# Down-projection weight blocks that hold two contraction rows of both experts of a pair

## The edit

Each of the two down blocks of a pair now holds two contraction rows of both experts, in the form that gate and up blocks have. The down product runs block by block, each time over both output halves, and reports the first block read after its part. The last pair is treated like the others; its separate second-half loads and their semaphore are gone.

```diff
             def expert_read(l, p, i):
-                if i in (0, 2):
-                    sp.wait_ge(first_read, 2 * PAIRS * l + 2 * p + i // 2 + 1)
+                if i in (0, 2, 4):
+                    sp.wait_ge(first_read, 3 * PAIRS * l + 3 * p + i // 2 + 1)
                 else:
                     full(sp, (("gate", p) if i == 1 else ("up", p) if i == 3 else ("down", p, 1), l))
...
-                        if i < 4:
-                            lo = KD // 2 * (i % 2)
-                            sp.dma_start(slot_space(slot).rearrange("p (j k n) -> p j k n", j=2, k=KD // 2),
-                                         w[l, 2 * p:2 * p + 2, :, lo:lo + KD // 2, :].rearrange("j p k n -> p j k n"))\
-                                .then_inc(slot_landed[slot], 16)
-                        else:
-                            n = KF // parts
-                            sp.dma_start(slot_space(slot).rearrange("p (k n) -> p k n", k=KF)[:, 0:n, :],
-                                         w[l, 2 * p + i - 4, :, 0:n, :]).then_inc(slot_landed[slot], 16)
-                for j in range(2):
-                    slot = weights["expert", l, PAIRS - 1, 4 + j][0]
-                    sp.dma_start(slot_space(slot).rearrange("p (k n) -> p k n", k=KF)[:, KF // 2:KF, :],
-                                 w_down[l, 2 * PAIRS - 2 + j, :, KF // 2:KF, :]).then_inc(last_half, 16)
+                        k = w.shape[3] // 2
+                        lo = k * (i % 2)
+                        sp.dma_start(slot_space(slot).rearrange("p (j k n) -> p j k n", j=2, k=k),
+                                     w[l, 2 * p:2 * p + 2, :, lo:lo + k, :].rearrange("j p k n -> p j k n")).then_inc(slot_landed[slot], 16)
...
                 def down(p):
-                    w = [landed(("expert", l, p, 4 + j)).rearrange("p (k n) -> p k n", k=KF) for j in range(2)]
                     taken(pe, (("turn", p), l))
-                    for part in range(2 if p == PAIRS - 1 else 1):
-                        ks = range(2 * part, 2 * part + 2) if p == PAIRS - 1 else range(KF)
-                        if part == 1:
-                            pe.wait_ge(last_half, 32 * (l + 1))
+                    for part in range(2):
+                        w = landed(("expert", l, p, 4 + part)).rearrange("p (j k n) -> p j k n", j=2, k=KF // 2)
                         for half in range(2):
                             key = (("down", p, half), l)
                             bank = begin(key) if part == 0 else ps[banks[key][0]]
-                            for k in ks:
+                            for i in range(KF // 2):
+                                k = KF // 2 * part + i
                                 for g in range(4):
                                     j, b = g % 2, (g // 2 + turned(p)) % 2
                                     c = j * PLACES + b * SLOTS
                                     mm = pe.matmul(bank[32 * g:32 * g + 32, :], hidT[:, k, c:c + SLOTS],
-                                                   w[j][:, k, half * 512:(half + 1) * 512], start=(k == 0), stop=(k == KF - 1))
-                            if ks[-1] == KF - 1:
+                                                   w[:, j, i, half * 512:(half + 1) * 512], start=(k == 0), stop=(k == KF - 1))
+                            if part == 1:
                                 done(key, mm)
+                        if part == 0:
+                            mm.then_inc(first_read, 1)
```

More of the change, by code:

```diff
@@ L407, in build @@
         y_out, kv_out, m0_clear, eps_set = sem("y_out"), sem("kv_out"), sem("m0_clear"), sem("eps_set")
-        first_read, last_half = sem("first_read"), sem("last_half")
+        first_read = sem("first_read")
         sum_step = sem("sum_step")
@@ L565, in _ @@
                 for p in range(PAIRS):
-                    parts = 2 if p == PAIRS - 1 else 1
                     for i, w in enumerate(blocks):
```

## The computation

```python
def _moe(h, w_router, b_router, w_gate, w_up, w_down):
    ...
    hid = jax.nn.silu(jnp.einsum('nd,edf->nef', xt, w_gate)) * jnp.einsum('nd,edf->nef', xt, w_up)
    hid = hid * gates.astype(hid.dtype)[..., None]
    y = jnp.einsum('nef,efd->nd', hid, w_down)      # f = 512, d = 1024, e = 16, float32
```

## Where the time went without the edit

| What the profile shows | value |
|---|---|
| profiled execution, its own time | 802.08 us |
| its span | 800.3 us |
| mean granted clock of TensorE | 0.993 |
| TensorE matmuls busy | 761.7 us (95%) |
| VectorE busy | 329.3 us (41%) |
| ScalarE busy | 158.1 us (20%) |
| main DMA queue: packets, MB | 48080, 285.30 |
| idle of TensorE ahead of gate and up (L1099), ended by a load of w_e_up | 3.7 us |
| median from issue to landing of a down block in `ring` | 22.2 us |

### Its profile

How to read it: one execution, slowest core, us unless ns; L and a number is a source line. 1 busy time by engine, 2 the same in 40 slices (tenths; PEclk the granted TensorE clock), 3 DMA queues, 4 the chain that set the end, 5 groups by cost and what they waited for, 6 DMA issues and landing times.

```text
span 800.3 us, 10926 instructions
## 1 busy us (share of the span) xinstructions
PE 761.7 (95%) x4685; PEld 403.4 (50%) x4691; DVE 329.3 (41%) x534; ACT 158.1 (20%) x355; POOL 56.6 (7%) x69
## 2 busy tenths in 40 slices
PE   3899999989999999999889999999999999999997
PEld 2364547866534434444234646688753443444423
DVE  0379467513422331223218965782332223212323
ACT  2202125401412002020003111261131201202001
POOL 0040060100200000000000003300010000000000
PEclk9999999989999999999999999999999999999999
DMA  8999809997999999999999880579969999999993
GB/s 351 397 381 379 352 7 387 405 373 315 425 422 425 423 421 424 427 418 424 422 403 410 311 317 0 190 292 394 379 245 405 428 425 420 424 427 418 424 422 154
DMA packets 49857, 289.41 MB, mean 362 GB/s; under 512 B 3400, under 2 KB 5760, under 8 KB 23696
## 3 DMA queue, kind: packets, MB, share of 16 engines
q1 hardware_dynamic: 48080, 285.30, 87.7%
q0 software_dynamic: 1488, 3.31, 1.2%
q10 hardware_dynamic: 240, 0.08, 0.0%
HBM read 286.31 MB, written 2.37 MB: 361 GB/s over the span
## 4 chain that ended last, share of the span: by engine, by line
PE 77%; DMA 15%; DVE 3%; issue 2%; SPq 2%; ACT 1%; POOL 0%; ACTq 0%; DVEq 0%
PE ps L1099 22%; PE ps L764 14%; PE ps L1129 12%; DMA ring<-in_w_e_up 9%; PE ps L1014 6%; PE ps L1083 4%; DMA ring<-in_w_in 3%; PE ps L639 3%; PE ps L1144 2%; PE ps L778 2%; SPq L544 1%; DMA ring<-in_x_sample 1%; DMA out_new_state_n<-nst 1%; PE ps L1111 1%; PE ps L892 1%
## 5 line engine op out<-in xcount | busy, mean ns | idle before, releaser
L1099 PE MATMUL ps<-ring,xe 128*64 128x512 f32 x688 | 151.6, 594 | 3.7 <-DMA ring<-in_w_e_up 3.7
L764 PE MATMUL ps<-ring,hT 128*128 128x512 f32 (+1 forms) x320 | 125.3, 551 | 2.6 <-DMA ring<-in_w_in 2.6
L1099 PEld LDWEIGHTS ps<-ring,xe 128*64 128x64 f32 x688 | 48.6, 137 | 104.7 <-issue 100.1
L764 PEld LDWEIGHTS ps<-ring,hT 128*128 128x128 f32 x320 | 60.2, 190 | 64.3 <-issue 58.2
L1129 PE MATMUL ps<-ring,ex 128*32 128x512 f32 x736 | 92.1, 594 | 0.2 <-issue 0.2
L1991 DVE COPY ye<-ps 64x512 f32<-64x512 f32 (+1 forms) x28 | 19.3, 689 | 162.8 <-PE ps L1129 162.6
L1014 PE MATMUL ps<-hT,ring 128*128 128x256 f32 x256 | 59.3, 391 | 0.0
L1975 DVE RECIPROCAL ex<-ex 128x512 f32<-128x512 f32 x16 | 53.6, 3353 | 0.6
L1014 PEld LDWEIGHTS ps<-hT,ring 128*128 128x128 f32 x256 | 49.5, 196 | 8.1 <-issue 1.0
L1129 PEld LDWEIGHTS ps<-ring,ex 128*32 128x32 f32 x736 | 26.0, 110 | 52.2 <-issue 49.5
L1973 DVE TENSOR_SCALAR ex<-ex 128x512 f32<-128x512 f32 x16 | 6.8, 427 | 109.4 <-ACT ex L1525 109.4
(11 more groups left out here) (270 smaller groups left out, 809.4 us busy)
## 6 DMA issues: line engine op xcount, KB each, us to landing
ring<-in_w_mod SPq DMA_DIRECT2D x24, 2048.0 KB, 19.5
ring<-in_w_e_up SPq DMA_DIRECT2D x23, 2048.0 KB, 19.0
ring<-in_w_e_gate SPq DMA_DIRECT2D x20, 2048.0 KB, 22.7
ring<-in_w_e_down SPq DMA_DIRECT2D x19, 2048.0 KB, 22.2
ring<-in_w_in SPq DMA_DIRECT2D x10, 2048.0 KB, 23.3
beside<-in_w_e_gate SPq DMA_DIRECT2D x8, 2048.0 KB, 25.3
beside<-in_w_e_down SPq DMA_DIRECT2D x7, 2048.0 KB, 19.5
beside<-in_w_e_up SPq DMA_DIRECT2D x5, 2048.0 KB, 17.7
```

Of the source, the lines that this page charges most:

```text
L764: mm = pe.matmul(bank[:, 0:width], hT[:, k, b * P:(b + 1) * P], w[:, k, :], start=(k == 0), stop=(k == KD - 1))
L1099: mm = pe.matmul(bank[PLACES * j:PLACES * j + PLACES, :], xe[:, k, c:c + PLACES], w[:, j, i, :], start=(k == 0), stop=(k == KD - 1))
```

## Timing with the edit

Change in run time: +0.27%.

The changed kernel takes 804.56 us (median of 17 runs, 801.99 to 807.39) against 802.57 us before (17 runs, 800.31 to 804.25). The ratio is 1.0027, with a 95% interval of 1.0019 to 1.0035: slower by about 2.2 us.

A forecast was written before the change was run, and what follows sets the result against it. The prediction took DMA to set the end of the expert stage, with TensorE full too. From 801.32 us it took off 0.6 us for layer 1's dip, giving 800.7 us, between 798.0 and 803.2 us.

The forecast's parts named there:

- The last pair moves the same bytes in the same order: Last pair of a layer's expert stage: the same bytes come in the same order as before, in fewer transfers.
- The product's new order: Down product: the later end of the first output half lies off the path, its copy hidden under the next gate.
- the one on packets: Down blocks: packets fall from 16 to 8 KB; if that cost 2%, 3.2 us longer; slower by over 0.5%: 0.07.
- the named 804.5 us: Time named for the slower case: 32 down blocks of 5 us costing 2% more, both layer ends bound by DMA.
- The start that it was added to: Time of the kernel before that the prediction started from: 801.32 us, the median of three runs.
- one mean rate of 423 GB/s: Main DMA queue in the expert stage: the rate at which four blocks of 2048 KB last about 20 us.
- The dip at the start of layer 1's expert stage: Layer 1's first loads: queue nearly dry before the load at 614.47 us; 415 against 423 GB/s over 30 us loses 0.6 us.
- The early release: First down block's slot: released at the middle of the down product, about 3.5 us earlier; counts only where the queue runs low.
- winning that back ends the DMA stream 0.6 us earlier, and the end follows: Layer 1's expert stage: regaining the loss at its start ends the DMA stream, and so the stage, 0.6 us earlier.

## Review

### Why the prediction missed

**What was right.** In the expert stage (from a layer's first gate product to the up product that waits for the last up block) DMA is full but for the start, and it sets the end of both layers; TensorE's own work follows the last load. The last pair moves the same bytes in the same order. The product's new order was put off the path: with it alone the kernel took 802.57 us against 802.67, and though a small cost of it isn't excluded (ratio 0.9995 to 1.0024), the loss comes without it.

**What failed.** The forecast was 800.7 us, a gain of 0.6 us; the change cost about 2.2 us. The step that failed is the one on packets. The halving of the down packets from 16 to 8 KB was named, as the way to a slower kernel, at an assumed 2% of a down block's time (3.2 us for 32 blocks, 804.5 us in all), and left out of the sum, with no reason given. It had no chance of its own either: 804.5 us lies above the stated range, which ends at 803.2 us, yet less than 0.5% above the start. It should have been the main term.

The main cause of the slower kernel is that the DMA queue, which sets the end, carries the same bytes in more packets. With the new blocks alone, the product in its old order and both slots released at its end, the kernel took 804.40 us. With the old blocks merely split into 8 KB packets it took 804.12 us. With 4 KB packets, from the same places in memory, it took 807.66 us. The kernel before, run beside these three, took 802.67 us. A packet (a contiguous run that an engine moves as one piece) more costs an engine 8.6 ns. The 28 down blocks concerned have 128 packets more each, 224 on each of 16 engines: 1.9 us, within what the measured ratio leaves room for (1.5 to 2.8 us). The two expert stages of the profiled execution are 1.06 and 0.79 us longer.

That the named 804.5 us comes so near to the measured 804.56 us is luck. The price was too high: 1.4% of a down block's time by the bytes moved instead of 2%, and 28 blocks instead of 32, since those of the last pairs came in 8 KB packets before. The start that it was added to was too low by about as much.

**The price was there to be read.** In the trace of the kernel before, between 640 and 740 us, a packet of 16 KB takes 615.6 ns on average, and one of 8 KB, as the gate and up blocks have them, 314.3 ns. Two of 8 KB take 13.0 ns (2.1%) longer than one of 16 KB; packets overlap a little, and 8.6 ns of it showed in the bytes moved. The prediction took one mean rate of 423 GB/s for all blocks.

**The gain that was forecast.** The dip at the start of layer 1's expert stage was real: the queue ran low, since the next block was issued only when a slot was read. The early release, which reports the first down block's slot read at the middle of the product, filled it: from 415 to 422 GB/s in 600 to 630 us. But the step "winning that back ends the DMA stream 0.6 us earlier, and the end follows" failed. With the new blocks but without the early release, the dip is there (349 against 426 GB/s in 615 to 620 us), and the stage of layer 1 takes 187.73 us, with it 187.83; the kernels took 804.40 and 804.56 us.

The traces of these two show where the gain went. Each load reports its landing in 16 parts, and counts as landed with the last of them. Counted from the start of the stage, the mean of the 16 comes 0.7 to 0.8 us earlier with the early release, in every load from the one landed at 623.5 us to the end of the stage: about the forecast gain, where it was forecast. The last of the 16 comes earlier too, by 0.4 us at first and by 1.0 us at 763 us. Then one part falls back by 1.4 us within a single load (a gate block, landed at 769.15 us) while the other fifteen keep their pace, and it stays behind. The last up block has its mean landing at 185.5 us of the stage, against 186.2 without the early release, but its last part at 187.8, against 187.7. So the end waits for the slowest of 16 parts, and one part's delay took the gain. What held that part isn't shown, nor, from one trace of each kernel, whether it is held in every execution; the medians show no gain.

**The base.** Part of the distance between the forecast and the measured time is the start: 801.32 us from three runs, 802.57 us from seventeen.

The Trainium skill, in "DMA: Bandwidth & Descriptors", section "Why small descriptors are slow (HBM only)", gives each packet a fixed overhead of about 3 cycles in the DMA engine, and calls it worth joining small ones only at 256 bytes or less. The trace agrees that there is a fixed cost, but has it at 8.6 ns, and packets of 8 KB still show it. If the 850 MHz of the same page's section "Where 436 GB/s comes from" is the clock of these cycles, 3 of them would be 3.5 ns, an estimate; the measurement decides.

### What to carry to other kernels

Where a saturated DMA queue sets the end, count packets as well as bytes: here a layout that halved the contiguous run of a load cost time although the runs were many kilobytes long. Before giving one rate to all loads, compare the length of packets of different sizes in the trace, or the rate over several loads; a window of a few microseconds swings with the packets that happen to start in it. An earlier release of a buffer is worth only what the last landing gains by it: a load has landed with its slowest part, so the mean of its parts can gain and the landing not.

### What the runs showed of the hardware

A packet costs a DMA engine 8.6 ns beyond its bytes, measured from 16 KB down to 4 KB with the queue always full (42.19 MB in 4709 packets against 41.66 MB in 7033, in 100 us). Splitting a 2048 KB load into two transfers with the same packets showed no cost clear of noise: 804.12 us, against 804.40 us for blocks of the same packet size that come in one transfer. The 16 parts of a load drifted apart in the full stream: in the changed kernel they land within 0.4 us of each other at 602 us, within 1.9 us at 763 us and within 3.3 us at 779 us. A dip of some 75 GB/s over 5 us in a full stream was filled, which made the mean landing of every later load of the stage 0.7 to 0.8 us earlier, but not the landing of the last part of the last up block.
